# Output projection in channel-major chunks of 128, with router and norm sums taken chunk by chunk and the first gather in four parts

### What does this kernel compute?

```python
merged = (g_nsa * (o_nsa @ w_branch_nsa[l]) + g_fox * (o_fox @ w_branch_fox[l])
          + g_mem_br * (o_mem @ w_branch_mem[l]))
x = x + merged @ w_out[l]
x = x + moe_ffn(rms_norm(x, g_ffn[l]), w_router[l], b_router[l], w_gate_up[l],
                b_gate_up[l], w_down[l], b_down[l])
return rms_norm(x, g_final)

def moe_ffn(h, ...):            # cut
    logits = (hf @ w_router + b_router)
    top_val, top_idx = lax.top_k(logits, TOP_K)
    gate = jax.nn.softmax(top_val, axis=-1)
    ...                         # each expert takes the tokens routed to it:
    gu = xt @ w_gate_up[e] + b_gate_up[e]
    g = jnp.minimum(gu[:, 0::2], SWIGLU_LIMIT)
    u = jnp.clip(gu[:, 1::2], -SWIGLU_LIMIT, SWIGLU_LIMIT)
    return ((u + 1.0) * g * jax.nn.sigmoid(SWIGLU_ALPHA * g)) @ w_down[e] + b_down[e]
```

### What was edited?

The projection now runs in eight chunks of 128 channels x 256 tokens: the weights are the stationary operand, the merged activations the moving one, and the result lies channel-major in `hT`. Two PSUM banks take turns. The input `x` is loaded to another place and transposed once at the start of the kernel, and this copy (`raw_xT`) gives the residual of each chunk. After each chunk TensorE takes the router's part of the chunk before (with the norm's gain folded into the router's weights) and transposes that chunk back into token rows; ScalarE squares each chunk, VectorE adds the squares up, and two products with a column of ones give the sums of the norm. ScalarE copies the rows out and scales them. The three turns of the bias rounding are placed between the chunks. SyncE loads the remaining slots after chunk 4 and chunk 8. Of the first gather, one quarter stays ahead of the first expert, three are inside it; the gate table, the largest count and its read are moved into the first expert too. The unit matmuls that only keep TensorE running (`keep_warm`) go from 7 and 6 to 5 and 3.

```diff
-                sp.dma_start(xs[:, b, :], x[0, P * b:P * b + P, :]).then_inc(x_in[b], 16)
+                sp.dma_start(x_raw[:, b, :], x[0, P * b:P * b + P, :]).then_inc(x_in[b], 16)
...
-            for s in range(NX, KC):
-                sp.wait_ge(group_used, NS - NG + s // 2 + 1)
-                slot_load(0, s, 0)
-            sp.wait_ge(router_done, 1)
-            for s in range(NX):
-                slot_load(1, s, 1)
+            for half in range(2):
+                sp.wait_ge(out_done, 4 * half + 4)
+                for s in range(2):
+                    slot_load(0, NX + 2 * half + s, 0)
+                for s in range(2):
+                    slot_load(1, 2 * half + s, 1)
...
             high_of(1)
+            for b in range(TB):
+                for half in range(2):
+                    a.wait_ge(raw_done, 2 * b + half + 1)
+                    a.activation(raw_xT[:, 4 * half:4 * half + 4, P * b:P * b + P],
+                                 ps[:, 4 + 2 * b + half, :].rearrange("p (c t) -> p c t", c=4), ACT.Copy
+                                 ).then_inc(raw_copied, 1)
             high_of(2)
...
@@ -712,19 +723,59 @@
             for part in range(3):
                 a.dma_start(bias_raw[NE * part:NE * part + NE, :], b_gate_up[0]).then_inc(biases_in, 16)
             a.wait_ge(biases_in, 48)
-            for part in range(3):
+
+            def round_bias(part):
                 rows = slice(0, NE * (3 - part))
                 if part:
                     a.wait_ge(bias_rest, part)
                 a.activation(bias_table[rows], bias_raw[rows], ACT.Copy).then_inc(bias_rounded, 1)
...
+            def square_of(j):
+
+                a.wait_ge(x2_ready, j + 1)
+                if j >= 3:
+                    a.wait_ge(sums_added, j - 2)
+                a.activation(squared[:, j % 2, :] if j else square_sum, hT[:, j, :], ACT.Square).then_inc(square_done, 1)
+
+            def copy_rows(half):
+
+                a.wait_ge(rows_done, half + 1)
+                for b in range(TB):
+                    a.activation(xs[:, b, 512 * half:512 * half + 512], ps[:, 2 + 2 * half + b, :], ACT.Copy
+                                 ).then_inc(rows_copied, 1)
+
+            def scale_rows(half):
+
+                for b in range(TB):
+                    cols = slice(512 * half, 512 * half + 512)
+                    a.activation(xn[:, b, cols], xs[:, b, cols], ACT.Copy, scale=stats[:, 2, 4 + b:5 + b]
+                                 ).then_inc(rows_scaled, 1)
+
+            round_bias(0)
+            square_of(0)
+            square_of(1)
+            round_bias(1)
+            square_of(2)
+            square_of(3)
+            round_bias(2)
             a.wait_ge(bias_rounded, 3)
             a.dma_start(bdown, b_down[0]).then_inc(bdown_in, 16)
             a.dma_start(gfin, g_final.partition_broadcast(P)).then_inc(gain_in, 16)
+            square_of(4)
+            copy_rows(0)
+            square_of(5)
+            a.activation(flag[:], eps[:], ACT.Sqrt)
+            square_of(6)
+            square_of(7)
+            a.wait_ge(sums_done, 1)
+            a.activation(stats[:, 1, 4:6], ps[:, 7, NE:NE + TB], ACT.Sqrt, scale=1.0 / D, bias=eps[:, 0:1]
+                         ).then_inc(roots, 1)
+            a.wait_ge(rows_copied, 2)
+            a.wait_ge(recips, 5)
+            scale_rows(0)
+            copy_rows(1)
+            a.wait_ge(rows_copied, 4)
+            scale_rows(1)
             a.wait_ge(route_step, 5)
...
-            rest_of_bias(0)
-            for task in range(4):
-                half, b = task // 2, task % 2
-                v.wait_ge(out_done, task + 1)
-                cols = slice(512 * half, 512 * half + 512)
-                v.tensor_tensor(xs[:, b, cols], ps[:, 2 * b + half, :], xs[:, b, cols], ALU.add).then_inc(x2_ready, 1)
-                if task == 1:
-                    rest_of_bias(1)
-                if task == 2:
-                    normalise(xs, 0, 4, xn).then_inc(xn_ready, 1)
-                    for t in range(8, 10):
-                        to_hT(hT, 2, t, t - 4)
-            for t in range(10, 12):
-                to_hT(hT, 2, t, t - 4)
-            normalise(xs, 1, 5, xn).then_inc(xn_ready, 1)
-
-
             v.wait_ge(late_in, 32)
+            v.tensor_tensor(wrout[:], wrout[:], gains[:, 2, :].unsqueeze(2).to_broadcast([P, KC, NE]), ALU.mult
+                            ).then_inc(gain_folded, 1)
+
+            def residual_of(j):
+
+                v.wait_ge(out_done, j + 1)
+                v.tensor_tensor(hT[:, j, :], ps[:, j % 2, 0:T], raw_xT[:, j, :], ALU.add).then_inc(x2_ready, 1)
+
+            def add_square(j):
+
+                v.wait_ge(square_done, j + 1)
+                if j >= 2:
+                    v.wait_ge(sums_added, j - 1)
+                v.tensor_tensor(square_sum, square_sum, squared[:, j % 2, :], ALU.add).then_inc(sums_added, 1)
+
+            for j in range(KC):
+                residual_of(j)
+                if j >= 2:
+                    add_square(j - 1)
+                if j in (0, 2):
+                    rest_of_bias(j // 2)
+
+            v.wait_ge(roots, 5)
+            v.reciprocal(stats[:, 2, 4:6], stats[:, 1, 4:6]).then_inc(recips, 1)
+            v.wait_ge(recips, 5)
             v.wait_ge(router_done, 1)
             for b in range(TB):
 
-                i = v.scalar_tensor_tensor(lg[:, b, :], ps[:, 0, NE * b:NE * b + NE], stats[:, 2, 4 + b:5 + b],
...
-            v.reduce_max(cntf, ps[:, 1, TB * NE:(TB + 1) * NE], AX).then_inc(route_step, 1)
-            v.wait_ge(route_step, 9)
-            v.tensor_scalar(posm[:, :, 0:NE], posm[:, :, 0:NE], 1.0, None, ALU.subtract).then_inc(route_step, 1)
-            v.tensor_copy(cnti[:], cntf).then_inc(tables_ready, 1)
-            v.wait_ge(route_step, 10)
-            v.wait_ge(tables_ready, 1)
-            most = v.value_load(cnti[0:1, 0:1], min_val=0, max_val=T)
+            v.wait_ge(route_step, 8)
...
                     one_hot(0, 0)
+                most = None
                 for quarter in range(4):
                     gathered(level, 0, quarter, 0, 2 + quarter)
+                    if quarter == 0 and isinstance(level, int):
+                        gate_table()
+                        v.wait_ge(tables_ready, 1)
+                        most = v.value_load(cnti[0:1, 0:1], min_val=0, max_val=T)
...
+            v.reduce_max(cntf, ps[:, 1, TB * NE:(TB + 1) * NE], AX).then_inc(route_step, 1)
+            v.wait_ge(route_step, 9)
+            v.tensor_copy(cnti[:], cntf).then_inc(tables_ready, 1)
+            v.wait_ge(rows_copied, 4)
+
+            def gate_table():
+                v.wait_ge(route_exp, 2)
+                v.reciprocal(r4, s4).then_inc(route_step, 1)
...
                     i = t.transpose(ps[:, bank, P * c:P * c + P], view[:, 4 * half + c, :], ident[:])
                 i.then_inc(xT_done, 1)
 
+            t.wait_ge(masks_ready, 1)
+            for b in range(TB):
+                t.wait_ge(x_in[b], 16)
+                for half in range(2):
+                    for c in range(4):
+                        first = 512 * half + P * c
+                        i = t.transpose(ps[:, 4 + 2 * b + half, P * c:P * c + P], x_raw[:, b, first:first + P], ident[:])
+                    i.then_inc(raw_done, 1)
...
@@ -1532,41 +1604,54 @@
             def keep_warm(n):
 
                 for _ in range(n):
-                    mm(ps[:, 3, 0:T], ident[:], triU[:], start=True, stop=True)
+                    mm(ps[:, 0, 0:T], ident[:], triU[:], start=True, stop=True)
 
             w_out_parts = [stream_parts(f"out{half}") for half in range(2)]
-            for task in range(4):
-                half, b = task // 2, task % 2
+
+            def logits(j):
...
+                for b in range(TB):
+                    i = mm(ps[:, 6 + b, 0:NE], hT[:, j, P * b:P * b + P], wrout[:, j, :], start=j == 0, stop=j == KC - 1)
+                if j == KC - 1:
+                    i.then_inc(router_done, 1)
+
+            def rows_back(j):
+
+                for b in range(TB):
+                    i = t.transpose(ps[:, 2 + 2 * (j // 4) + b, P * (j % 4):P * (j % 4) + P], hT[:, j, P * b:P * b + P],
+                                    ident[:])
+                if j % 4 == 3:
+                    i.then_inc(rows_done, 1)
+
+            for j in range(KC):
+                half, cols = j // 4, slice(P * (j % 4), P * (j % 4) + P)
+                if j >= 2:
+                    t.wait_ge(x2_ready, j - 1)
                 for c in range(KC):
-                    if b == 0 and c % 2 == 0:
+                    if j % 4 == 0 and c % 2 == 0:
                         t.wait_ge(w_low_ready, first_piece(at[f"out{half}"]) + c // 2 + 1)
-                    if task == 0:
+                    if j == 0:
                         t.wait_ge(merged_low_ready, c // 2 + 1)
-                    if task == 3 and c == 5:
-
-                        t.wait_ge(x2_ready, 3)
```

(134 more changed lines are left out.)

11 lines of the change are left out of this document (1 added, 10 removed).

### What does the profiler show before the change?

The page is one execution under the profiler, slowest core; times in us unless marked ns, Lnnn a source line. Parts: engine busy times, 40 slices in busy tenths (PEclk is TensorE's granted clock), DMA queues, the critical chain, the costliest instruction groups (busy, mean ns, idle before and its releaser), DMA issues.

```text
span 1317.5 us, 15755 instructions
## 1 busy us (share of the span) xinstructions
PE 1214.7 (92%) x6075; PEld 607.3 (46%) x6075; DVE 412.0 (31%) x814; ACT 280.2 (21%) x496; POOL 5.6 (0%) x25
## 2 busy tenths in 40 slices
PE   6999999999899999999999999999999889999995
PEld 5889877877743333333333333333333333333332
DVE  7742555446431122221222222121212222122112
ACT  6543444423301111111111111111111111111111
POOL 1000000000000000000000000000000000000000
PEclk9999999999799999999999999999999999999998
DMA  9636331316779999999999999999999999999993
GB/s 330 228 97 214 107 129 65 128 65 215 276 290 403 423 424 423 425 423 423 423 424 423 424 424 422 423 424 425 424 423 423 424 422 425 424 424 424 424 424 129
DMA packets 83622, 450.85 MB, mean 342 GB/s; under 512 B 14132, under 2 KB 15444, under 8 KB 34292
## 3 DMA queue, kind: packets, MB, share of 16 engines
q1 hardware_dynamic: 83204, 448.28, 83.7%
q10 hardware_dynamic: 336, 1.44, 0.3%
HBM read 448.64 MB, written 1.05 MB: 341 GB/s over the span
## 4 chain that ended last, share of the span: by engine, by line
PE 50%; SPq 28%; DMA 9%; DVE 6%; issue 3%; ACT 2%; ACTq 0%; DVEq 0%
SPq L449 28%; PE ps L1626 16%; PE ps L1662 8%; DMA ring<-in_w_gate_up 6%; PE ps L1251 4%; PE ps L1253 4%; PE ps L1252 4%; PE ps L1344 3%; PE ps L1597 2%; DMA extra<-in_w_gate_up 2%; PE ps L1511 1%; PE ps L1475 1%; PE ps L1651 1%; DVE early L1171 1%; DVE early L1174 1%
## 5 line engine op out<-in xcount | busy, mean ns | idle before, releaser
L1144 DVE TENSOR_TENSOR xs<-ps,xs 128x1024 f32<-128x1024 f32 x66 | 80.7, 1224 | 579.0 <-PE ps L1597 568.8
L1626 PE MATMUL ps<-ring,mT 128*64 128x512 f32 x768 | 178.0, 598 | 8.3 <-DMA ring<-in_w_gate_up 7.1
L1662 PE MATMUL ps<-ring,early 128*64 128x512 f32 x768 | 170.1, 595 | 16.5 <-ACT early L741 16.5
L1626 PE MATMUL ps<-ring,hT 128*64 128x512 f32 x768 | 175.5, 597 | 3.8 <-DMA ring<-in_w_gate_up 3.4
L736 ACT ACTIVATE early<-early 128x512 f32<-128x512 f32 x32 | 20.2, 630 | 527.4 <-DVE early L1165 527.4
L1626 PEld LDWEIGHTS ps<-ring,mT 128*64 128x64 f32 x768 | 51.9, 136 | 124.5 <-issue 100.8
L1662 PEld LDWEIGHTS ps<-ring,early 128*64 128x64 f32 x768 | 53.0, 137 | 117.0 <-issue 95.9
L1626 PEld LDWEIGHTS ps<-ring,hT 128*64 128x64 f32 x768 | 52.4, 136 | 116.4 <-issue 101.8
L1251 PE MATMUL ps<-hT_high,ring_high 128*128 128x256 f32 x288 | 85.5, 297 | 1.2 <-PE ps L1253 0.9
L1252 PE MATMUL ps<-hT_low,ring_high 128*128 128x256 f32 x288 | 81.3, 282 | 0.0
L1253 PE MATMUL ps<-hT_high,ring_low 128*128 128x256 f32 x288 | 81.3, 282 | 0.0
(11 more groups left out here) (278 smaller groups left out, 1295.4 us busy)
## 6 DMA issues: line engine op xcount, KB each, us to landing
ring<-in_w_gate_up SPq DMA_DIRECT2D x192, 1024.0 KB, 26.3
ring<-in_w_down SPq DMA_DIRECT2D x96, 1024.0 KB, 26.5
extra<-in_w_gate_up SPq DMA_DIRECT2D x64, 1024.0 KB, 25.7
extra<-in_w_down SPq DMA_DIRECT2D x32, 1024.0 KB, 26.0
ring<-in_w_in SPq DMA_DIRECT2D x11, 2048.0 KB, 8.9
ring<-in_w_mem_kv SPq DMA_DIRECT2D x2, 2048.0 KB, 10.2
ring<-in_w_out SPq DMA_DIRECT2D x2, 2048.0 KB, 7.8
ring<-in_w_in SPq DMA_DIRECT2D x4, 512.0 KB, 6.9
```

Of the source, the lines that this page charges most:

```text
L1144: v.tensor_tensor(xs[:, b, :], ps[:, bank:bank + 2, :].rearrange("p h n -> p (h n)"), xs[:, b, :], ALU.add).then_inc(added, 1)
L1626: i = mm(ps[half, k, :], x_of[:, c, :], places[pos][:, F * h + 512 * k:F * h + 512 * k + 512], start=False, stop=c == KC - 1)
L1662: i = mm(ps[half, 5, :], lhs, places[pos][:, 1024 * k + 512 * h:1024 * k + 512 * h + 512], start=s == 0 and k == 0, stop=s == 3 and k == 1)
```

### How long did it take before?

| what | us |
|---|---|
| median of 3 runs | 1321.35 (1320.41 to 1323.41) |
| profiled execution, its own time | 1319.35 |
| its span | 1317.5 |
| TensorE busy | 1214.7 (92%) |
| VectorE busy | 412.0 (31%) |
| ScalarE busy | 280.2 (21%) |
| moved by DMA | 450.85 MB, mean 342 GB/s |
| first product of the output projection starts | 317.56 |
| its products, start to start (512 columns) | 0.233 |
| last product ends | 342.94 |
| a transpose of the rows back, fp32 (8 in 1.09 us) | 0.136 |
| router products, 16 a token block | 3.6 |

### Faster or slower?

Change in run time: +0.34%.

The changed kernel takes 1326.39 us (median of 6 runs, 1324.26 to 1326.73) against 1320.99 us before (6 runs, 1319.5 to 1324.22): the ratio is 1.0034, with a 95% interval of 1.0021 to 1.0047. It is slower by 0.34%, 5.4 us between the medians. The span of the profiled execution grew from 1317.5 to 1325.0 us.

A forecast was written before the change was run, and what follows sets the result against it. A TensorE, ScalarE and VectorE chain bounds projection to first expert, then the full weight stream. Gains of 1 + 2.6 + 1.4 = 5 us gave 1316.5 us, between 1310 and 1321.

The forecast's parts named there:

- the 5 us forecast: Whole change: 1 us up to the logits, 2.6 us to the gather, 1.4 us inside the first expert.
- behind it the weight stream runs full: After the first expert: stream full (DMA share 1.01), so the end moves with the moment that expert frees its slots.
- The pacing of the projection: Projection: VectorE's folded gain and bias rounding hold chunks 1 and 2; logits read near 355, 1 us forward.
- Its own terms: Projection to logits: products 22.4 us, logits and transposes between chunks 5 us, work behind the last chunk 2.3 us.
- the count: Projection to logits, without VectorE's pacing: the logits would come 7 to 8 us forward.
- From the logits to the gather: Logits to gather: shorter filler, no subtraction, no value load ahead of selection; 5.6 us instead of 8.2, 2.6 us less.
- The gather inside the first expert: First expert: only 1.8 us of gather ahead of the weights, the rest paid inside; 1 to 1.5 us of waits disappear.
- The way to slower that was named: Projection: new gaps draw the lower clock, which stays for chunks 1 to 7; about 1329 us, chance of slower 0.10.

### Why was the prediction wrong?

**The main cause.** The change is slower by 5 us because its new one-column tile `ones`, allotted ahead of the buffer `extra`, moved that buffer off a multiple of 256 bytes. `extra` takes a quarter of the expert weights, and the weight stream bounds the kernel from the first expert to the end. With the tile's address alone undone (allotted last) the changed kernel took 1321.55 us and not 1326.39; with the address alone done (extra moved by 32 bytes in the kernel before, no other edit) the old kernel took 1326.04 us and not 1321.20. Both differences are 4.8 us. Moves by 64 and 128 bytes cost about as much (1326.92 against 1320.47 and 1325.72 against 1321.15 us), a move by 256 bytes nothing (1320.75 us against 1321.15), and with the ring put on 256 bytes too the old kernel fell to 1312.65 us. The packets of 8192 bytes go with it: 314.1, 311.8 and 309.5 ns on average with none, with extra, and with both on the boundary. From the restart of the stream behind the first expert to the end, four kernels with neither buffer on the boundary took 926.1 to 926.6 us, six with `extra` on it 920.0 to 921.3 us and the one with both 913.5 us, whatever the order of work. An estimate from the packets, 0.74% more over the 890 us that the stream still runs from 400 us on, gives 6.6 us, the upper end of what these traces show.

The page "DMA: Bandwidth & Descriptors" of the Trainium skill, section "How a descriptor splits into AXI transactions", says of reads that a descriptor is cut into transactions of 256 bytes which must each start on a multiple of 256; in its table, 576 bytes take three from byte 0 and four from byte 224. The boundary agrees with these runs, which show it on the destination's side in SBUF. An estimate from the page's rule, for 8192 bytes, is one transaction more on 32, or 3.1%; the runs show 1.5% (309.5 to 314.1 ns), the same for 32, 64 and 128 bytes past the boundary. They show the boundary and its price; that further transactions are the reason is not shown.

**What was left of the gain.** With the address put right, the change was worth nothing measurable: 1321.55 against 1321.20 us, ratio 0.9993 (0.9983 to 1.0003). So the 5 us forecast would have been missed without the tile too, by the step inside the first expert, below.

**The step that failed first: "behind it the weight stream runs full".** The forecast was that the end moves only with the moment at which the first expert frees its slots, as the stream runs full from there. It does run full, with a DMA share of 1.01 before and after, but the prediction took the rate of a full stream as fixed, and asked only when it starts. The cause is one added line, `ones = sb("ones", [P, 1])`, ahead of the stream's destination. It cost 4.8 us.

**The pacing of the projection: right.** Forecast was that the gain folded into the router's weights and then the bias rounding would hold chunks 1 and 2, so that products ran for about 35.5 us and the logits came near 355 us. They ran from 319.05 to about 354.1 us, 35 us, and the logits were read at 356.85 us, 1.9 us later than forecast, of which 1.5 us is the later start. That start hangs on the granted clock between 120 and 160 us, which fell in this trace and not in that of the kernel before. It fell in 7 of 11 traces, with the old order of work too, and the sixteen early transposes of `x`, added alone to the kernel before, left it up and the time unchanged (1320.51 against 1320.47 us). Putting the gain and the bias turns out of the chunks' way shortened the span from the first product to the logits by 2.5 us in the trace (1.9 us are left of it when the first expert frees its first slot) and took the time from 1321.55 to 1316.01 us. So these waits, by the trace, ate about 2 us of the gain. The rest of the 5.5 us between the medians is not shown to be theirs: in the two traces 3.1 us of it is the start of the projection, 320.4 instead of 323.5 us. The prediction also held that without VectorE the logits would come 7 to 8 us earlier. Its own terms (22.4, 5 and 2.3 us from a start at 317.56) add up to 8.6 us; the count enters no sum. In the run just named 1.7 us of wait for a residual stayed, and the clock fell too (0.79 from 328 to 336 us). What each of these costs no run separates.

**From the logits to the gather: right.** Forecast was that shorter filler and a shorter selection would make it 5.6 us instead of 8.2; measured were 5.2 (356.85 to 362.06).

**The gather inside the first expert: wrong in sign.** Forecast was that the expert would be 1 to 1.5 us shorter, counted from the gather, because waits would disappear; that was 1.4 of the 5 us. There were none: TensorE was busy from 364.10 to 389.80 us in the kernel before, with gather, weights and bias products back to back, so moving three quarters of the gather behind the first slot reordered its work and removed nothing. From gather to clamp it took 28.4 us instead of 25.8. The second half of the down bias moved from the fifth slot to behind the last, VectorE adds it to the residual for 1.22 us, and it does so ahead of the clamp in program order: the clamp waited for it until 390.46 us though its own operands had been ready from 387.3 us. With that add put behind the activation, and the address mended, the stretch from the first freed slot to the restart of the stream fell from 29.9 to 27.7 us and the time from 1321.55 to 1317.04 us. That this is close to the 1316.5 us forecast for the change is in part luck: the edit is not in the change, and in the traces it explains 2.3 us of these 4.5. In the changed kernel TensorE's gap of 2.00 us ahead of the transposes was also followed by the lower clock (0.63 from 392 to 400 us) and down products of 10.09 us instead of 7.09; in the run with only the address mended the same gap was there and the clock stayed up, so those 3 us, of which 1.7 us reach the restart of the stream, are a matter of the single execution.

**The way to slower that was named: it came, and cost little.** It was that gaps in the projection would bring the lower clock for chunks 1 to 7, for a time of about 1329 us. The lower clock did come in the gap of 4.52 us ahead of chunk 1 (0.61 from 324 to 332 us; products 0.214 us apart instead of 0.118), but for that chunk only, and behind chunk 2 TensorE still waited 0.44 us for the second residual, which the bias rounding held until 336.19 us, so a faster chunk 1 would have waited longer. This was not the reason for the outcome. That the time came near 1329 us has another cause, the address.

### What carries over to other kernels?

Where a DMA stream bounds a kernel, print the start addresses of its destinations before and after every change of the buffers: a small tile allotted ahead of them can undo a change, or be its whole effect. Big destinations belong first, or behind tiles padded so that they start on a multiple of 256 bytes. Before counting a gain from work moved into a later stage, look whether the engine waited at all in the stage it leaves, and what now stands in program order ahead of the instruction that frees the next buffer.

### What was not expected of the hardware?

- A load of 1 MB with rows of 8192 bytes into SBUF runs at 426 GB/s with all destinations on a multiple of 256 bytes, 424 with 4 of 16 slots on it, 421 with none; packets of 309.5, 311.8 and 314.1 ns.
- With four of sixteen slots on the boundary, 84 to 100% of the packets of seven places in a row, not of four, take 309 ns, and more than half in the two beside them. Why places of the ring gain too is open.
- The granted clock falls to its lower level for 3 to 14 us between 120 and 160 us in 7 of 11 traces and stays up in 4, with the same waits of TensorE (at most 1.1 us at a time). Projections start at 317.2 to 317.6 us without and at 319.1 to 323.5 us with such falls, which is as much as the executions of one kernel spread. What brings them on is open.
